# A hybrid decoder layer on eight cores: every engine's program re-sorted by modelled input times

## The chip, the cores and the metric
One Trainium2 chip, eight cores, one sample of the batch on each; the cores do not exchange data. The metric is device time in microseconds (us) of the slowest core. TensorE runs the matmuls, VectorE, ScalarE and GpSimd the rest, SyncE and GpSimd issue the transfers. In the profile they are PE, DVE, ACT, POOL and SP.

## The reference
Per sample, x is (2048, 1024):

```
h  = RMSNorm(x) * (1 + sc1) + sh1          # six modulation vectors from silu(c) @ W_ada
q, k, v, forget, xin, B, C = split(h @ W_in)
A  = softmax(rms(q) rms(k)^T / 8 + F[t] - F[s], causal) v      # 8 heads of 64, F = cumsum(log sigmoid)
Bc = B * causal_dwconv3(C * xin)           # 512 channels
x  = x + g1 * (concat(A, Bc) @ W_out)
h2 = RMSNorm(x) * (1 + sc2) + sh2
u  = causal_dwconv3(h2 @ W_up);  y = (silu(u_gate) * u_val) @ W_down     # D_FF 2816
x  = x + g2 * y
```

## The kernel before
The sequence is cut into 16 tiles of 128 rows and four chunks (`tc`) of 512. The stages, with their place in the profiled span of core 4:

- Prologue (0 to 69 us): eight panels of W_ada make shift and scale (`me`). Row tiles of x are loaded in two buffers `X[t % 2]`, normalised (`na`: Square, Ln, Exp on ACT, a multiply on DVE, which writes `XN`), transposed on PE (`nb`) and written scaled and shifted to `HT` (`ev`, 8 small DVE instructions, L778; tiles 1 and 3 on ACT).
- Projections of a chunk: `v` (four groups of 8 matmuls, L480), forget gate `fg`, K groups `qk 4..7`, conv groups `cx, cc, cb` (four times), Q groups `qk 0..3`. A K or Q group is copied out of PSUM by DVE (L815, into one of two buffers `QC`), squared by ACT (L650), summed per head by one matmul (`fin`, L515), turned into 1/rms by ACT (Ln L658, Exp L660, one of two buffers `RS`) and multiplied in by POOL for K (L974) or by DVE for Q (L827, L832). A `QC` buffer is free again when that multiply is done.
- Attention of the chunk before is woven into the projections of chunks 1 to 3, and attention of chunk 3 into the output projection (`oa`, `o`): items `s` (scores, L545), exp on ACT (L682), a mask on POOL, `p` (L561), and per head `e` (ACT, then DVE). During this PSUM banks 6 and 7 are all that projections, `fin`, `nb` and `mod` have.
- From 567 us the feed-forward in two halves of 1024 rows: 22 panels of W_up, each two `u` (gate and value, 16 matmuls, L578), and then 16 groups `y` of W_down (L595). A `u` is scaled by ACT (`u`, L711), in the second half given its two edge columns by POOL (L1020), and finished by two DVE instructions (L902, L905). ACT makes silu (L715), and the product goes to DVE (L919) or, for odd panels, POOL (L1045). A panel of W_up is loaded into one of three buffers by POOL (L943).

Order is all in one list, `SEQ`, written by `build_sequence()`. Every engine walks the same list and takes the units that concern it, so a unit's parts on PE, DVE, ACT, POOL and SP all hold one place: where `fin` stands for PE, there stand Ln and Exp for ACT and the multiply for DVE or POOL. `merge()` weaves attention into projections by hand-given weights. Engines are in order: whatever waits at the head of an engine's program holds all behind it. SP issues the loads of x at the place of `na`, with waits of its own:

```python
                if u[0] == "na" and u[1] + 2 < NT:
                    t = u[1]
                    sp.wait_ge(s["v_xn"], t + 1)
                    sp.wait_ge(s["a_ssq"], t + 1)
                    if t < 6:

                        sp.wait_ge(s[("d_ada6", "d_ada7", "d_wk", "d_wc0", "d_wc2", "d_wc3")[t]], 16)
                    sp.dma_start(out=X[t % 2], in_=Dm["x"][rows(t + 2), :]).then_inc(s["d_x%d" % (t % 2)], 16)
```

The weights come through POOL's queue in the order W_ada, `w_v`, `w_k`, `w_c` (four), `w_q`.

Of the kernel before, what the change touches and what calls it, by code (L numbers as in the profile page):

```python
# [13 lines left out]
NT = 16  # L14
# [18 lines left out]
    "v_set", "v_oh", "v_gqk", "v_me", "v_a1", "v_xn", "v_ev", "v_v", "v_f", "v_qc", "v_q", "v_conv", "v_md", "v_a2",  # L33
# [24 lines left out]
def merge(a, b, lead):  # L58

    wa, wb = sum(w for _, w in a), sum(w for _, w in b) * lead  # L60
    out, i, k, da, db = [], 0, 0, 0.0, 0.0
    while i < len(a) or k < len(b):
        if k == len(b) or (i < len(a) and da * wb <= db * wa):
            out.append(a[i][0])
            da += a[i][1]
            i += 1
        else:
            out.append(b[k][0])
            db += b[k][1]
            k += 1  # L70
    return out


# [14 lines left out]
MASKED = ordinals([("m", i) for i, it in enumerate(ITEMS) if it[2] == "m"])  # L88


def attention_units(tc):

    mine = [i for i, it in enumerate(ITEMS) if it[0] == tc]
    out = [(("s", mine[0]), 0.45), (("s", mine[1]), 0.45)]
    late = None
    for n, i in enumerate(mine):
        if n + 2 < len(mine):
            out.append((("s", mine[n + 2]), 0.45))
        out.append((("p", i), 0.45))
        if late is not None:  # L100
            out.append((("e", late), 0.0))
            late = None
        if i in GROUP_END:
            late = GROUP_OF[i]
    out.append((("e", late), 0.0))
    return out
# [7 lines left out]
def projection_units(tc, extra):  # L114

    main = [group(("v", 4 * tc + t4)) for t4 in range(4)] + [group(("fg", tc))]
    prev = None
    for n in (4, 5, 6, 7):
        main.append(group(("qk", tc, n)) + ([("fin", tc, prev)] if prev is not None else []))
        prev = n  # L120
    for j in range(4):
        main.append(group(("cx", tc, j)) + ([("fin", tc, prev)] if prev is not None else [])
                    + group(("cc", tc, j)) + group(("cb", tc, j)))
        prev = None
    for n in (0, 1, 2, 3):
        main.append(group(("qk", tc, n)) + ([("fin", tc, prev)] if prev is not None else []))
        prev = n
    main.append([("fin", tc, prev)])
    out = []
    for n, us in enumerate(main):  # L130
        out += [(u, 0.2 if u[0] == "fin" else 0.85) for u in us]
        out += [(u, {"nb": 0.6, "mod": 1.0, "g1": 0.9}.get(u[0], 0.0)) for u in extra.get(n, [])]
    return out


def build_sequence():
    seq = []
    norm_at = {0: 0, 1: 1, 2: 3, 3: 5}
    for i in range(8):
        seq.append(("me", i))  # L140
        for t in range(4):
            if norm_at[t] == i:
                seq.append(("na", t))
        if i >= 2 and i % 2 == 0 or i == 7:
            seq.append(("nb", {2: 0, 4: 1, 6: 2, 7: 3}[i]))
    seq.append(("na", 4))
    for t in range(4):
        seq.append(("ev", t))
    for tc in range(4):
        extra = {}  # L150
        if tc < 3:
            for k, n in enumerate((3, 7, 10, 14)):
                t = 4 * (tc + 1) + k
                extra[n] = [("nb", t), ("ev", t)] + ([("na", t + 1)] if t + 1 < NT else [])
# [9 lines left out]
        seq += merge(proj, attention_units(tc - 1), 1.1) if tc else [u for u, w in proj]  # L164
    outs = []

    def out_tile(t):
        return [(u, 0.85) for u in group(("oa", t)) + group(("o", t))]

    outs += out_tile(0) + out_tile(1)  # L170
    for t in range(12):
        if t < 8:
            outs.append((("na", 16 + t), 0.0))
        if t + 2 < 12:
            outs += out_tile(t + 2)
        if t == 5:
            outs.append((("pre",), 0.0))
        if t < 8:
            outs += [(("nb", 16 + t), 0.6), (("ev", 16 + t), 0.0)]
    seq += [("x5",)] + merge(outs, attention_units(3), 1.0)  # L180
    for hf in range(2):
        for j in range(NJ):
            idx = hf * NJ + j
            for n in (2 * idx, 2 * idx + 1):
                seq.append(("u", n))
                if n < 4:
                    seq += group(("oa", 12 + n)) + group(("o", 12 + n))
                if n in (8, 9):
                    seq.append(("g2", n - 8))
            if j >= 1:  # L190
                seq += [("si", idx - 1), ("gt", idx - 1)]
        idx = hf * NJ + NJ - 1
        seq += [("si", idx), ("gt", idx), ("yx", hf)]
        if hf == 0:
            seq.append(("edge",))
        seq += [("ya", hf, g) for g in range(4)]
        for g in range(16):
            seq += [("yb", hf, g) if g < 4 else ("y", hf, g), ("ye", hf, g)]
            if hf == 0 and g >= 3 and g <= 11:
# [1005 lines left out]
```

## Time and profile before

| | us |
|---|---|
| median of three runs | 1057.29 (1056.92 to 1057.74) |
| the profiled execution, whole | 1058.9 |
| its span on core 4, the slowest | 1057.4 |
| PE busy | 890.7 |
| DVE, ACT, POOL busy | 574.9, 465.7, 216.3 |

The span runs from the first to the last instruction of a core; the execution's own time lies 1.5 us above it. PE is the busiest engine by far, so what matters is where it is idle and where its granted clock is below full.

### The profile page before, as it was taken

Reading aid. Unit: us, or ns where it says so; the run is one execution under the profiler, and the core shown is the slowest. Engines: PE = TensorE matmul, PEld = TensorE weight load, DVE = VectorE, ACT = ScalarE, POOL = GpSimd, SP = SyncE. Lnnn points to the kernel's source line nnn. Section 1 sums busy time; section 2 is a strip of 40 time slices with the busy share of each in tenths; the row PEclk is TensorE's granted clock in tenths of the full one; section 3 lists DMA queues with packets and bytes.
Section 4 is the critical chain, followed back from the end, with each engine's and each line's share of the span. In section 5 each row is a group of like instructions: output and inputs, shape, how many; then the busy total and the mean of one; then the engine's idle time right before and its main releaser. Section 6 shows DMA issues by size and latency. Waiting matters only on the chain.

```text
span 1057.4 us, 15212 instructions; the slowest of 8 cores (1049.6 to 1057.4 us)
## 1 busy us (share of the span) xinstructions
PE 890.7 (84%) x4512; PEld 407.0 (38%) x4512; DVE 574.9 (54%) x886; ACT 465.7 (44%) x686; POOL 216.3 (20%) x289
## 2 busy tenths in 40 slices
PE   1146965868697878979999999999999999999998
PEld 1112422333243423424444444444444444444443
DVE  4144644455344433344453587788484677777432
ACT  2034335545565556758884344445220444444000
POOL 3002202311331126400010123333000132232000
PEclk9998989998789789969999999999999999999999
DMA  9994013332321012123365798677252433433142
GB/s 160 188 196 103 21 40 72 65 73 46 67 41 41 1 51 61 41 85 115 120 147 181 191 160 119 105 124 121 71 207 78 95 72 69 80 63 58 44 149 87
DMA packets 29311, 100.59 MB, mean 95 GB/s; under 512 B 3248, under 2 KB 4528, under 8 KB 28848
## 3 DMA queue, kind: packets, MB, share of 16 engines
q0 software_dynamic: 13968, 47.98, 28.2%
q1 hardware_dynamic: 15264, 51.64, 15.0%
q8 instruction: 40, 0.66, 0.2%
q14 instruction: 39, 0.32, 0.1%
HBM read 129.75 MB, written 16.78 MB: 139 GB/s over the span
## 4 chain that ended last, share of the span: by engine, by line
PE 58%; DMA 13%; ACT 9%; DVE 9%; issue 8%; POOL 2%; ACTq 1%; DVEq 0%; POOLq 0%; SPq 0%
PE ps L578 22%; PE ps L480 14%; PE ps L595 13%; DMA arena<-w_up 6%; DMA arena<-w_k 4%; PE ps L545 4%; PE ps L561 4%; ACT arena L682 2%; DVE arena L815 2%; DVE arena L778 2%; ACT arena L658 1%; DMA arena<-x 1%; ACT arena L619 1%; POOL arena L974 1%; ACT arena L711 1%
## 5 line engine op out<-in xcount | busy, mean ns | idle before, releaser
L480 PE MATMUL ps<-arena 128*128 128x512 bf16 x1056 | 285.6, 408 | 46.7 <-DVE arena L778 14.4
L578 PE MATMUL ps<-arena 128*128 128x512 bf16 x1408 | 307.2, 379 | 6.9 <-DMA arena<-w_up 6.9
L578 PEld LDWEIGHTS ps<-arena 128*128 128x128 bf16 x1408 | 136.8, 98 | 175.6 <-issue 13.8
L480 PEld LDWEIGHTS ps<-arena 128*128 128x128 bf16 x1056 | 104.7, 103 | 181.2 <-issue 88.6
L682 ACT ACTIVATE arena<-ps 128x1024 bf16<-128x1024 f32 (+2 forms) x160 | 140.5, 894 | 71.6 <-PE ps L545 68.0
L595 PE MATMUL ps<-arena 128*128 128x512 bf16 x704 | 153.6, 379 | 0.0
L902 DVE SCALAR_TENSOR_TENSOR arena<-ps,arena 128x1023 f32<-128x1023 f32 x88 | 112.6, 1279 | 73.5 <-ACT arena L711 37.6
L711 ACT ACTIVATE arena<-ps,arena 128x1024 f32<-128x1024 f32 x88 | 97.7, 1111 | 124.1 <-PE ps L578 62.5
L905 DVE SCALAR_TENSOR_TENSOR arena<-ps,arena 128x1022 f32<-128x1022 f32 x88 | 112.7, 1281 | 9.2
L595 PEld LDWEIGHTS ps<-arena 128*128 128x128 bf16 x704 | 68.5, 98 | 81.2
L545 PE MATMUL ps<-arena 128*128 128x512 bf16 (+1 forms) x320 | 90.2, 367 | 11.1 <-ACT arena L682 9.0
L561 PE MATMUL ps<-arena 128*128 128x512 bf16 (+1 forms) x320 | 87.7, 358 | 2.9 <-ACT arena L682 1.9
L991 POOL TENSOR_SCALAR_AFFINE_SELECT arena<-arena 128x256 bf16<-128x256 bf16 x64 | 28.2, 444 | 256.2 <-ACT arena L682 255.2
L619 ACT ACTIVATE arena<-arena 128x1024 bf16<-128x1024 f32 x32 | 33.7, 1055 | 81.8 <-DMA arena<-x 50.9
L778 DVE TENSOR_SCALAR arena<-ps,arena 128x128 bf16<-128x128 bf16 x240 | 62.9, 332 | 5.5 <-PE ps L504 5.4
L1045 POOL TENSOR_TENSOR arena<-arena 128x1024 bf16<-128x1024 f32 x20 | 47.2, 2362 | 86.3 <-ACT arena L715 69.4
L932 DVE TENSOR_TENSOR arena<-ps,arena 128x512 f32<-128x512 f32 x32 | 22.0, 688 | 68.8 <-PE ps L595 68.7
L974 POOL TENSOR_TENSOR arena<-arena 64x512 bf16<-64x512 f32 x32 | 40.4, 1262 | 89.4 <-ACT arena L660 88.1
L650 ACT ACTIVATE arena<-arena 128x512 bf16<-128x512 f32 x32 | 20.1, 630 | 85.4 <-DVE arena L815 80.1
L884 DVE TENSOR_TENSOR arena<-ps,arena 64x512 bf16<-64x512 f32 x32 | 22.0, 688 | 58.8 <-ACT arena L696 58.7
L757 DVE TENSOR_SCALAR arena<-arena 128x1024 bf16<-128x1024 f32 x32 | 25.0, 782 | 52.6 <-ACT arena L624 52.3
L710 ACT ACTIVATE arena<-ps 128x2 f32<-128x2 f32 x44 | 7.6, 172 | 96.2 <-PE ps L578 34.6
(83 smaller groups left out, 677.1 us busy)
## 6 DMA issues: line engine op xcount, KB each, us to landing
arena<-w_up POOLq DMA_DIRECT2D x44, 512.0 KB, 6.6
arena<-x SPq DMA_DIRECT2D x32, 512.0 KB, 5.0
arena<-w_ada POOLq DMA_DIRECT2D x24, 512.0 KB, 6.3
arena<-x1d SPq DMA_DIRECT2D x24, 512.0 KB, 4.7
x1d<-arena SPq DMA_DIRECT2D x16, 512.0 KB, 3.9
out<-arena SPq DMA_DIRECT2D x16, 512.0 KB, 2.7
arena<-w_down POOLq DMA_DIRECT2D x22, 256.0 KB, 10.5
arena<-w_out SPq DMA_DIRECT2D x8, 512.0 KB, 3.5
```

Source lines behind the costliest of these rows:

```text
L480: ins = pe.matmul(bank(BANK[u]), lhs, rhs, start=kc == 0, stop=kc == 7)
L545: ins = pe.matmul(P[:, off:off + n], KPAD[:, h, kb * 128:(kb + 1) * 128], QPAD[:, h, q0:512], start=True, stop=True)
L561: ins = pe.matmul(A[:, q0:512], VT[kb][:, h // 2, c0:c0 + 128], PT[i % 3][:, off:off + n], start=kb == 4 * tc, stop=i in GROUP_END and kb ...
L578: ins = pe.matmul(P[:, t2 * 512:(t2 + 1) * 512], UPAN[idx % 3][:, kc, gv * 128:(gv + 1) * 128], H2T[kc][:, hf * 1024 + t2 * 512:hf * 1024 ...
L595: ins = pe.matmul(bank(BANK["y", hf, g]), GT[j][:, t8 * 128:(t8 + 1) * 128], WDN[:, j, nh * 512:(nh + 1) * 512], start=j == 0, stop=j == N ...
L682: act.activation(out=PT[i % 3][:, 0:width], in_=bank(BANK[u], 2)[:, 0:width], func=AF.Exp).then_inc(s["a_p"], 1)
L711: act.activation(out=AC[n % 4], in_=P, func=AF.Copy, scale=pk["fcw"][:, 3 * cc + 2:3 * cc + 3]).then_inc(s["a_sc"], 1)
L778: dve.tensor_scalar(out=dst, in0=P[:, c * 128:(c + 1) * 128], scalar1=a[:, c:c + 1], scalar2=b, op0=ALU.mult, op1=ALU.add).then_inc(s["v_e ...
L902: dve.scalar_tensor_tensor(out=ac[:, 1:1024], in0=P[:, 0:1023], scalar=pk["fcw"][:, 3 * cc + 1:3 * cc + 2], in1=ac[:, 1:1024], op0=ALU.mul ...
L905: dve.scalar_tensor_tensor(out=ac[:, 2:1024], in0=P[:, 0:1022], scalar=pk["fcw"][:, 3 * cc:3 * cc + 1], in1=ac[:, 2:1024], op0=ALU.mult, o ...
L974: pool.tensor_tensor(out=KPAD[rows, h, tc * 512:(tc + 1) * 512], in0=QC[k % 2][rows, :], in1=RS[k % 2][rows, :], op=ALU.mult).then_inc(s[" ...
L1045: pool.tensor_tensor(out=GT[j], in0=AC[(2 * idx) % 4], in1=AC[(2 * idx + 1) % 4], op=ALU.mult).then_inc(s["p_gt"], 1)
```

## The change
The units are taken apart, and each part is a unit with a place of its own: `na` becomes `ns` (ACT) and `xn` (DVE and SP); `qk` has `qc` (DVE copy) and `sq` (ACT square); `fin` has `rl` (Ln, Exp) and `km` or `qm` (the multiply); the forget gate's DVE chain becomes `f1`, `f2`, `f3`; `cc` becomes `cz` and `ct`; `s` has `ex` and `mk`; `e` becomes `el` and `em`; `u` has `sc`, `ed` and `st`. `tensor_order()` writes PE's order, nearly as before (the last `fin` of a chunk goes behind the next chunk's first group), and `build_sequence()` adds up modelled costs along it and gives every part a time; the list is sorted by these. No arithmetic is changed. SP's waits for weights ahead of a load of x go, but for one.

```diff
+def cost(u):
+    if u[0] in ("s", "p"):
+        return sum(0.02 + n * 0.00042 for _, _, n, _ in ITEMS[u[1]][3])
+    return {"h": 0.86, "v": 0.86, "fg": 0.86, "qk": 0.86, ... "fin": 0.22,
+            "nb": 0.6, "mod": 0.6, "g1": 0.5, "g2": 0.5, "me": 0.6, "u": 3.43, ...}.get(u[0], 0.0)
...
 def projection_units(tc, extra):
...
-    main.append([("fin", tc, prev)])
+    if tc:
+        main[0] = main[0] + [("fin", tc - 1, 3)]
...
+    for t in range(4):
+        put((7.0, 9.0, 17.0, 21.0)[t], ("ns", t))
+        put((9.0, 11.0, 19.0, 23.0)[t], ("xn", t))
+        put((13.5, 17.5, 25.5, 29.5)[t], ("nb", t))
+        put(40.0 + t // 2, ("ea" if t % 2 else "ev", t))
+    now = 45.0
+    for u in tensor_order():
+        if u[0] == "na":
+            put(now, ("ns", u[1]))
+            put(now + 1.8, ("xn", u[1]))
+            continue
+        put(now, u)
+        now += cost(u)
...
+        elif u[0] == "qk":
+            put(now + 0.1, ("qc",) + key)
+            put(now + 0.9, ("sq",) + key)
+        elif u[0] == "fin":
+            put(now + 0.1, ("rl",) + key)
+            put(now + 1.5, ("km" if u[2] >= 4 else "qm",) + key)
...
+        elif u[0] == "u":
+            put(now + 0.1, ("sc",) + key)
+            put(now + 1.2, ("ed",) + key)
+            put(now + 1.3, ("st",) + key)
+            if u[1] % 2:
+                put(now + 0.6, ("si", u[1] // 2))
+                put(now + 3.95, ("gt", u[1] // 2))
...
+    return [u for _, _, u in sorted(timed)]
...
-                    if t < 6:
-                        sp.wait_ge(s[("d_ada6", "d_ada7", "d_wk", "d_wc0", "d_wc2", "d_wc3")[t]], 16)
+                    if t == 2:
+                        sp.wait_ge(s["d_wv"], 16)
```

DVE in the prologue, from the fourth W_ada panel to the first copies of `v`. L757 (L808 after) is the normalising multiply, L730, L731 and L742 (L781, L782, L793) serve the W_ada panels, L778 (L829) is `ev`, the write to `HT`. Before:

```order
24 L757 TENSOR_SCALAR arena<-arena 128x1024
31 L757 TENSOR_SCALAR arena<-arena 128x1024
38 L757 TENSOR_SCALAR arena<-arena 128x1024
39 L778 TENSOR_SCALAR arena<-ps,arena 128x128 x16
40 L782 CAST arena<-ps 128x4x2x64 x4
```

After:

```order
34 L781 CAST arena<-arena 32x2048
35 L782 CAST arena<-arena 32x512
36 L793 TENSOR_TENSOR arena<-ps,arena 128x2
37 L829 TENSOR_SCALAR arena<-ps,arena 128x128 x16
38 L833 CAST arena<-ps 128x4x2x64
39 L808 TENSOR_SCALAR arena<-arena 128x1024
40 L833 CAST arena<-ps 128x4x2x64 x3
```

The multiply of row tile 4 stood ahead of the writes to `HT` and now stands behind them and behind the first copy of `v`.

ACT in chunk 0's K groups: L650 (L701) is the square of a group, L658 and L660 (L709, L711) its Ln and Exp, L619 to L624 (L670 to L675) a row tile's statistics. Before:

```order
22 L643 ACTIVATE arena<-arena 128x512
23 L650 ACTIVATE arena<-arena 128x512 x2
24 L658 ACTIVATE arena<-ps,arena 128x512
25 L660 ACTIVATE arena<-arena 128x512
26 L650 ACTIVATE arena<-arena 128x512
27 L658 ACTIVATE arena<-ps,arena 128x512
28 L660 ACTIVATE arena<-arena 128x512
```

After:

```order
22 L694 ACTIVATE arena<-arena 128x512
23 L701 ACTIVATE arena<-arena 128x512
24 L709 ACTIVATE arena<-ps,arena 128x512
25 L711 ACTIVATE arena<-arena 128x512
26 L701 ACTIVATE arena<-arena 128x512
27 L709 ACTIVATE arena<-ps,arena 128x512
28 L711 ACTIVATE arena<-arena 128x512
29 L670 ACTIVATE arena<-arena 128x1024
30 L672 ACTIVATE arena<-arena 128x1
31 L675 ACTIVATE arena<-arena 128x1
32 L701 ACTIVATE arena<-arena 128x512
```

Before, the square of group n + 2 stands ahead of the Ln of group n + 1; now that Ln comes first.

POOL in the second half of the feed-forward, two panels' worth: L1020 (L1081) are the edge columns of one `u`, L943 (L1004) a load of a W_up panel, L1045 (L1106) the product of an odd panel. Before:

```order
149 L1020 TENSOR_TENSOR arena<-arena 128x2 x2
150 L943 DMA arena<-w_up 128x2048
151 L1020 TENSOR_TENSOR arena<-arena 128x2 x2
152 L943 DMA arena<-w_up 128x2048
153 L1045 TENSOR_TENSOR arena<-arena 128x1024
```

After:

```order
150 L1004 DMA arena<-w_up 128x2048
151 L1081 TENSOR_TENSOR arena<-arena 128x2 x2
152 L1004 DMA arena<-w_up 128x2048
153 L1081 TENSOR_TENSOR arena<-arena 128x2
154 L1106 TENSOR_TENSOR arena<-arena 128x1024
155 L1081 TENSOR_TENSOR arena<-arena 128x2
```

A panel's load no longer stands behind the edge columns of the following two `u`, and the product now stands ahead of the edge columns of the next panel's first `u`.

## Rows read from the trace of the kernel before
**Rows 1.** Windows by stage, core 4: busy us of each engine, granted clock:

```profile
core 4: us, PE busy (x) PEld busy (x) DVE busy (x) ACT busy (x) POOL busy (x), PEclk, DMA share, GB/s
69.00:144.00 75.00, 55.46 (x242) 24.37 (x243) 42.14 (x96) 29.08 (x59) 14.45 (x12) 0.90 0.35 76
144.00:460.00 316.00, 248.11 (x1342) 111.46 (x1340) 140.01 (x288) 179.89 (x272) 91.00 (x106) 0.89 0.22 48
460.00:567.00 107.00, 101.67 (x514) 46.98 (x515) 47.54 (x111) 82.74 (x115) 8.49 (x19) 0.95 0.48 140
816.00:977.00 161.00, 154.62 (x710) 68.30 (x709) 119.95 (x97) 68.32 (x65) 42.99 (x72) 1.00 0.39 73
```

**Rows 2.** Timeline of ACT and PE, prologue (start, us, instruction, idle before and releaser):

```profile
46.45 1.06 ACT L619 ACTIVATE arena<-arena 128x1024 bf16<-128x1024 f32 x1 [27.30 <-DMA arena<-x]
54.86 1.06 ACT L619 ACTIVATE arena<-arena 128x1024 bf16<-128x1024 f32 x1 [6.58 <-DMA arena<-x]
64.66 1.06 ACT L619 ACTIVATE arena<-arena 128x1024 bf16<-128x1024 f32 x1 [7.97 <-DMA arena<-x]
...
11.83 0.57 PE L493 MATMUL ps<-arena 128*128 128x1 bf16 x16 [11.83 <-DMA arena<-w_ada]
17.13 0.57 PE L493 MATMUL ps<-arena 128*128 128x1 bf16 x16 [4.73 <-DMA arena<-w_ada]
...
32.46 0.57 PE L493 MATMUL ps<-arena 128*128 128x1 bf16 x16 [2.41 <-DMA arena<-w_ada]
```

**Rows 3.** Issue of x tile 2; issue of w_v and its landing (ns, us):

```profile
L1071 SPq DMA_DIRECT2D arena<-x x1: 328/328/328, 32.3 to 32.3; - x1
...
L947 POOL DMA_DIRECT2D arena<-w_v x1: 596/596/596, 5.9 to 5.9; - x1
...
DMA to landing us min/median/max: 38.6/38.6/38.6
```

**Rows 4.** Timeline of PE, chunk 0:

```profile
69.69 9.35 PE L480 MATMUL ps<-arena 128*128 128x512 bf16 x32 [10.91 <-DVE arena L778]
...
88.69 0.59 PE L515 MATMUL ps<-arena 128*128 128x512 bf16 x1 [4.03 <-ACT arena L650]
...
128.95 0.58 PE L515 MATMUL ps<-arena 128*128 128x512 bf16 x1 [2.45 <-ACT arena L650]
...
142.93 0.58 PE L515 MATMUL ps<-arena 128*128 128x512 bf16 x1 [4.56 <-ACT arena L650]
```

**Rows 5.** Timeline of POOL, ACT and DVE, K groups of chunk 0:

```profile
91.00 2.60 POOL L974 TENSOR_TENSOR arena<-arena 64x512 bf16<-64x512 f32 x2 [38.11 <-ACT arena L660]
96.72 2.59 POOL L974 TENSOR_TENSOR arena<-arena 64x512 bf16<-64x512 f32 x2 [3.13 <-ACT arena L660]
...
94.59 0.63 ACT L650 ACTIVATE arena<-arena 128x512 bf16<-128x512 f32 x1 [3.80 <-DVE arena L815]
...
106.86 1.24 DVE L844 COPY arena<-arena 128x2 f32<-128x2 f32 x1
```

**Rows 6.** Waits of PE, chunks 1 to 3 (144 to 460 us): us, times, longest:

```profile
PE ps L515 <- DVE arena L778: 8.8, 3, 3.3
PE ps L480 <- DVE arena L859: 6.3, 2, 3.4
PE ps L545 <- ACT arena L682: 5.3, 5, 4.4
PE ps L515 <- ACT arena L650: 4.2, 2, 2.3
```

**Rows 7.** PE's projections by line, 144 to 567 us: busy, mean ns, idle before:

```profile
L480 PE MATMUL ps<-arena 128*128 128x512 bf16 x791 | 219.9, 408 | 35.7 <-ACT arena L658 12.1 <-DVE arena L815 9.2 <-DVE arena L859 6.3
```

**Rows 8.** Groups by line, second half's panels (816 to 977 us):

```profile
L902 DVE SCALAR_TENSOR_TENSOR arena<-ps,arena 128x1023 f32<-128x1023 f32 x43 | 55.0, 1280 | 35.8 <-POOL arena L1020 35.7
L1045 POOL TENSOR_TENSOR arena<-arena 128x1024 bf16<-128x1024 f32 x10 | 23.7, 2369 | 1.0 <-ACT arena L715 0.8
L919 DVE TENSOR_TENSOR arena<-arena 128x1024 bf16<-128x1024 f32 x10 | 12.2, 1215 | 0.0
```

More of the change, by code:

```diff
@@ L55, in ordinals @@
     return at
[L58 to L71, printed above, removed]
 ITEMS = []
@@ L116, in projection_units, with merge, tensor_order @@
     main = [group(("v", 4 * tc + t4)) for t4 in range(4)] + [group(("fg", tc))]
[L117 to L120, printed above, removed]
+    main += [group(("qk", tc, 4))]
+    main += [group(("qk", tc, n)) + [("fin", tc, n - 1)] for n in (5, 6, 7)]
     for j in range(4):
[L122 to L127, printed above, removed]
-    main.append([("fin", tc, prev)])
+        main.append(group(("cx", tc, j)) + ([("fin", tc, 7)] if j == 0 else []) + group(("cc", tc, j)) + group(("cb", tc, j)))
+    main += [group(("qk", tc, 0))]
+    main += [group(("qk", tc, n)) + [("fin", tc, n - 1)] for n in (1, 2, 3)]
+    if tc:
+        main[0] = main[0] + [("fin", tc - 1, 3)]
     out = []
     for n, us in enumerate(main):
-        out += [(u, 0.2 if u[0] == "fin" else 0.85) for u in us]
-        out += [(u, {"nb": 0.6, "mod": 1.0, "g1": 0.9}.get(u[0], 0.0)) for u in extra.get(n, [])]
-    return out
[L136 to L148, printed above, removed]
+        out += us + extra.get(n, [])
+    return out
+def merge(a, b, lead):
+    wa, wb = sum(cost(u) for u in a), sum(cost(u) for u in b) * lead
+    out, i, k, da, db = [], 0, 0, 0.0, 0.0
+    while i < len(a) or k < len(b):
+        if k == len(b) or (i < len(a) and da * wb <= db * wa):
+            out.append(a[i])
+            da += cost(a[i])
+            i += 1
+        else:
+            out.append(b[k])
+            db += cost(b[k])
+            k += 1
+    return out
+def tensor_order():
+    order = []
     for tc in range(4):
         extra = {}
+        if tc == 0:
+            extra[0] = [("na", 4)]
         if tc < 3:
@@ L194, in build_sequence @@
         if hf == 0:
-            seq.append(("edge",))
-        seq += [("ya", hf, g) for g in range(4)]
+            order.append(("edge",))
+        order += [("ya", hf, g) for g in range(4)]
         for g in range(16):
-            seq += [("yb", hf, g) if g < 4 else ("y", hf, g), ("ye", hf, g)]
-            if hf == 0 and g >= 3 and g <= 11:
+            order.append(("yb", hf, g) if g < 4 else ("y", hf, g))
+            if hf == 0 and 3 <= g <= 11:
                 if g < 11:
-                    seq.append(("na", 24 + g - 3))
+                    order.append(("na", 24 + g - 3))
@@ L758, in vector_program @@
                                       op0=ALU.mult).then_inc(s["v_xn"], 1)
[L759 removed]
+                elif u[0] == "ev":
                     t = u[1]
```

287 lines of the change are left out of this document (162 added, 125 removed).

## The prediction, made before the changed kernel ran

> **What bounds the kernel now.** I read the windows by stage first. PE is the engine to feed, and it is idle or slow almost only ahead of the feed-forward [rows 1]: 19.5 us idle in chunk 0 (69 to 144 us), 67.9 us in chunks 1 to 3 (316 us), 5.3 us in the output projection, 6.4 us in the second half's panels; the granted clock is 0.90, 0.89 and 0.95 of full speed in the first three. Before 69 us PE has next to nothing to do. The timeline of the prologue shows why: ACT stands idle until row tiles 2, 3 and 4 of x have landed, to 46.45, 54.86 and 64.66 us [rows 2]. Tile 2 was not issued until 32.3 us [rows 3], since SP waited for a W_ada panel, and the writes to `HT` stand behind tile 4, which no matmul of chunk 0 reads. So the first projection starts at 69.69 us [rows 4], though `w_v` had landed at 5.9 + 38.6 = 44.5 us [rows 3]. Inside chunk 0 PE waits at `fin` for ACT's square, up to 4.56 us a time [rows 4]: the square waits for DVE's copy, the copy for POOL's multiply of two groups back, while the Ln that the next multiply needs stands behind that square [rows 5]. In chunks 1 to 3 the list of PE's waits names the same kinds: a bank held by `ev`, by a modulation column or by a Ln, a square ahead of an exp [rows 6, 7]. In the second half PE waits for panels.
>
> **Front, -22 us.** With SP's waits gone, tiles 2 and 3 are issued at about 16 and 20 us. Alone a W_ada panel takes (32.46 - 17.13) / 5 = 3.1 us; beside a tile of x it took 17.13 - 11.83 = 5.3 us [rows 2]. A tile thus costs the stream 2.2 us. Before, about one of the two was moved ahead of `w_v`'s end; now both are. So `w_v` lands at 44.5 + 2.2, near 47 us, all else (four tiles, the eight panels) is there, and the first projection starts near 47.5: 22 us earlier. The transfers are not fewer; they are still at the limit until all weights are in, and this moves only what PE waits for.
>
> **What x gives back, +8 us.** Tiles 4 and 5 are now issued together when `w_v` has landed. Tiles 2 and 3, also two in flight beside large weights, were ready at 46.45 and 54.86 for an issue at 32.3 [rows 2, 3]: 22.6 us for both. By that tile 5 comes at 69 or 70 us, and on ACT its statistics stand ahead of the forget gate and the first square. I put some 5 us from there to the first `fin`: about 74.5 us against 88.69 [rows 4]. So 14 of the 22 us survive. Bounds: tile 5 early enough to cost nothing (the full 22), or another 5 us later.
>
> **Chunk 0's K and Q groups, -12 us.** Multiplies of K groups start 96.72 - 91.00 = 5.7 us apart [rows 5]. With Ln ahead of the next square, only the buffer's own loop is left: multiply ends at 93.60, square ends at 95.22 (1.6 us), `fin` to multiply took 91.00 - 88.69 = 2.3 us [rows 4, 5], multiply 2.6: 6.5 us for two groups, 3.3 each. Three steps save 7 us at most; a tile's statistics still stand between, so I take 5. The Q groups' `fin` ran from 128.95 to 142.93 [rows 4], 14 us. Now chunk 1 starts behind the third `fin`, two steps of about 3.6 us: 7 us saved. The conv groups keep their one buffer `XS` and their pace: nothing. Together chunk 1 starts 14 + 5 + 7 = 26 us earlier, near 118.
>
> **Chunks 1 to 3, -30 us.** From the list of PE's waits I take, as freed by the new places: of the 8.8 us behind `ev` (L778) 6, since `ev` of a chunk's last tile no longer stands behind the Q multiply; all 6.3 behind the modulation column (L859), which now stands ahead of the forget chain; of the 5.3 behind exp 3.5; the 4.2 of the last `fin` of a chunk, which has moved [rows 6]; and half of the 12.1 and 9.2 us behind Ln and the copy, 10.6 [rows 7]. That is 30.6 of 67.9. Bounds: 10 (only the moved `fin` and the column) and 50.
>
> **Clock, -10 us.** A granted clock of 0.89 over 316 us is 35 us of lost clock, at a PE that was busy 248 of 316 us some 27 us of work [rows 1]; the mean matmul there is 408 ns [rows 7]. The low stretches stand behind stalls. If 45% of these go, 12 us come back; I take 10, in bounds of 0 and 18.
>
> **Second half, -5 us.** A panel's load is no longer behind the edge columns, so PE's 6.4 us idle [rows 1] can go. But POOL's product now stands ahead of the next panel's edge columns, and DVE waits for those. The loop for two panels: four `u` of 2 x 1.28 plus 0.1 on DVE, one product of 1.22 there, 2.37 for one on POOL some 0.3 for edge columns and hand-overs beside [rows 8]: 14.7 us, against 154.62 / 11 = 14.05 us for PE [rows 1]. Over ten pairs that is 6.5 us of lag, of which the four PSUM buffers of `u` hide three `u` less one's finishing time, some 6. I take 5 of the 6.4 as gained, bounds 0 and 6.4.
>
> **A cost, +4 us.** DVE now works while POOL multiplies. A copy of two elements took 1.24 us while POOL's multiply ran, about the length of one such multiply, 1.3 us [rows 5]: DVE was held. The parts of the forget chain now stand between K groups, three such instructions in four chunks: 12 x 1.3 = 15 us if all were held and on the path, nothing if DVE waits there for POOL anyway, as its copies do. I take 4. (GPSIMD Engine Reference, section Key points, of the Trainium skill says that GpSimd shares its SBUF interfaces with VectorE, with contention for VectorE instructions in a two-port mode or with two SBUF inputs. By that rule the halves of the chain moved into POOL's multiplies are what suffers, and the sum would be 11 us higher; the row agrees that a hold exists.)
>
> **Sum.** -26 - 30 - 10 - 5 + 4 = -67 us (the -26 is front, give-back and chunk 0). The profiled execution took 1058.9 us, 1.5 above its span and 1.6 above the median shown, so 992 for it and 990 for a median. I say 990.
>
> **Rivals.**
> - *The waits only change their name in chunks 1 to 3.* Two PSUM banks, two `QC`, one `XS` remain, and ACT is busy 180 of 316 us there [rows 1]; a freed place may only bring the next wait. For it: PE's waits are many and short, 1 to 3 us. Against: several are plainly behind foreign work. Then chunks 1 to 3 give their lower bound of 10 and the clock nothing: -26 - 10 - 5 + 4 = -37, about 1020 us. Chance 0.2.
> - *The stalls mostly go.* Chunks 1 to 3 give 50 us and the clock 18, x gives back less: -30 - 50 - 18 - 6 = -104, about 953. Chance 0.15.
> - *Front without gain.* Tile 5 comes so late (over 85 us) that K groups start as before: only rows 2 speak for slow x beside weights, 22.6 us for two tiles is what they show. The total is then -67 + 14: 1004. Chance 0.07.
> - *The change does not do what it says:* the places are by a model whose matmul is always at the full clock; where PE is slower, parts stand as they did. It falls together with the first rival.
> - *Slower.* DVE and POOL in the panels: the product ahead of the edge columns closes a loop over DVE and POOL. It costs next to nothing until two panels take well over 14.05 us. To undo all gains it would need 67 us in eleven pairs, 6 more on each: 20 us where the rows add up to 14.7. Only a POOL product of over 7 us instead of 2.37 does that; then about 1060 or more. Chance 0.03.
>
> **How the numbers follow.** My forecast has 0.55, the first rival 0.2, the second 0.15, the third 0.07, slower 0.03. The range is to leave out 2 in 10 and reaches into both neighbours: 955 to 1028. A measurement of this kernel tells about 0.2%, 2 us, from no change. All cases but the last are well below: faster 0.95, same 0.02, slower 0.03.
>
> **What would show it.** First projection near 47.5 us and ACT's fifth and sixth row tile near 61 and 70; K multiplies 3.3 us apart; first scores near 118; PE idle in chunks 1 to 3 near 38 us with a clock above 0.93; in the second half no wait for `w_up`, DVE waiting for POOL's edge columns, PE idle about 1 to 3 us. The prediction fails if tile 5 is late, if new waits of PE behind ACT or DVE in chunks 1 to 3 sum to over 55 us, or if the panels fall behind PE.

## The result, and the profile after

The changed kernel takes 990.59 us (median of four runs, 988.64 to 991.94) against 1057.39 us of the kernel before beside it (1056.92 to 1057.74): a ratio of 0.9367, 95% interval 0.935 to 0.9384, 66.8 us faster. The profiled execution took 991.0 us with a span of 989.4 us on core 1, the slowest. Where executions of an experiment were disturbed by a lower clock on part of the chip, the ratio leaves the clearly disturbed ones out, and the profiled execution is given as its time.

The first view is again the windows by stage, now of core 1 and cut, to within 1 us, at the same instructions as [rows 1]: first projection, first scores, first `oa` stage, second half's panels.

```profile
core 1: us, PE busy (x) PEld busy (x) DVE busy (x) ACT busy (x) POOL busy (x), PEclk, DMA share, GB/s
47.00:118.60 71.60, 54.31 (x243) 24.12 (x244) 39.43 (x85) 26.39 (x50) 14.45 (x12) 0.93 0.67 139
118.60:397.50 278.90, 235.57 (x1346) 109.57 (x1344) 146.69 (x291) 182.96 (x277) 91.94 (x106) 0.94 0.25 55
397.50:502.00 104.50, 98.82 (x512) 45.78 (x510) 47.56 (x111) 81.57 (x114) 8.33 (x19) 0.98 0.47 146
752.00:909.00 157.00, 153.68 (x711) 68.83 (x708) 117.10 (x95) 66.53 (x64) 45.01 (x71) 1.00 0.41 74
```

The second row holds the bulk: chunks 1 to 3 take 278.9 us instead of 316; PE is idle there 43.3 us instead of 67.9, and busy 12.5 us less at a granted clock of 0.94 instead of 0.89. The timeline of PE in chunk 0 gives the front (compare [rows 4]):

```profile
47.39 8.63 PE L531 MATMUL ps<-arena 128*128 128x512 bf16 x32 [8.06 <-DMA arena<-w_v]
...
71.99 0.59 PE L566 MATMUL ps<-arena 128*128 128x512 bf16 x1 [3.45 <-ACT arena L701]
...
83.62 0.38 PE L566 MATMUL ps<-arena 128*128 128x512 bf16 x1 [0.98 <-ACT arena L701]
...
109.99 0.38 PE L566 MATMUL ps<-arena 128*128 128x512 bf16 x1 [3.10 <-ACT arena L701]
...
118.70 0.54 PE L596 MATMUL ps<-arena 128*128 128x512 bf16 x2
```

The first projection now waits for `w_v` and nothing else. ACT's row tiles, which set it before [rows 2], come from the timeline of ACT: tiles 2 and 3 at 25.87 and 30.82 us, tiles 4 and 5 (issued with `w_v`'s landing) here, and behind them the first square of K:

```profile
58.35 1.06 ACT L670 ACTIVATE arena<-arena 128x1024 bf16<-128x1024 f32 x1 [11.61 <-DMA arena<-x]
65.16 1.06 ACT L670 ACTIVATE arena<-arena 128x1024 bf16<-128x1024 f32 x1 [4.97 <-DMA arena<-x]
...
71.11 0.63 ACT L701 ACTIVATE arena<-arena 128x512 bf16<-128x512 f32 x1 [2.68 <-DVE arena L871]
```

The list of PE's waits in chunks 1 to 3 (us, times, longest), to be read beside [rows 6]:

```profile
PE ps L531 <- DVE arena L871: 13.6, 11, 2.2
PE ps L555 <- DVE arena L871: 5.9, 4, 2.8
PE ps L574 <- DVE arena L871: 4.1, 3, 2.8
PE ps L531 <- ACT arena L709: 3.9, 4, 1.8
PE ps L566 <- ACT arena L701: 3.2, 3, 1.3
PE ps L531 <- ACT arena L692: 3.0, 1, 3.0
...
PE ps L596 <- ACT arena L733: 1.3, 2, 1.1
```

L871 is DVE's copy of a K or Q group out of PSUM (L815 before), L709 the Ln (L658), L701 the square (L650), L733 the exp (L682). The waits of `fin` behind `ev` (8.8 us) and those behind the modulation column (6.3 us) are all but gone; those behind the copy are the largest now.

Starts of the stages, from the timelines of core 4 before and core 1 after:

| us | before | after | gap to the stage ahead |
|---|---|---|---|
| first projection | 69.7 | 47.4 | -22.3 |
| first K `fin` | 88.7 | 72.0 | +5.6 |
| last K `fin` of chunk 0 | 101.5 | 83.6 | -1.2 |
| first Q `fin` | 128.9 | 110.0 | -1.0 |
| first scores | 145.0 | 118.7 | -7.4 |
| first W_up panel | 566.9 | 501.9 | -38.7 |
| first half's down projection | 735.1 | 669.5 | -0.6 |
| second half's panels | 816.4 | 752.5 | +1.7 |
| second half's down projection | 976.5 | 908.6 | -4.0 |
| end | 1057.4 | 989.4 | -0.1 |

The two columns are the slowest core of each kernel. From the first scores to the first W_up panel, the stretch with the largest gain, core 1 itself took 418.4 us before and takes 383.2 us now: 35.2 us less, against 38.7 from core 4 to core 1.

### The profile page after: what moved, and what is told of

Read it like the earlier page. It is cut to its first block, busy times and chain, and to the rows that moved or that the text cites. A ratio compares the mean times of both kernels' runs of the same rounds, so it can differ in the third digit from the quotient of the medians.

```text
span 989.4 us, 15240 instructions; the slowest of 8 cores (983.8 to 989.4 us)
## 1 busy us (share of the span) xinstructions
PE 873.1 (88%) x4512; PEld 404.2 (41%) x4512; DVE 582.2 (59%) x886; ACT 466.7 (47%) x686; POOL 219.4 (22%) x289
## 4 chain that ended last, share of the span: by engine, by line
PE 65%; DVE 11%; issue 8%; DMA 7%; ACT 6%; POOL 2%; DVEq 0%; ACTq 0%; SPq 0%; POOLq 0%
PE ps L629 22%; PE ps L531 17%; PE ps L646 14%; PE ps L596 5%; PE ps L612 5%; DMA arena<-w_v 4%; DVE arena L963 3%; DMA arena<-x 2%; DVE arena L966 2%; DVE arena L829 1%; ACT arena L733 1%; DVE arena L871 1%; ACT arena L670 1%; PE ps L555 1%; POOL arena L1035 1%
## 5 line engine op out<-in xcount | busy, mean ns | idle before, releaser
L629 PE MATMUL ps<-arena 128*128 128x512 bf16 x1408 | 305.8, 379 | 2.5 <-DVE arena L966 2.5
L531 PE MATMUL ps<-arena 128*128 128x512 bf16 x1056 | 276.4, 398 | 35.1 <-DVE arena L871 13.6
L629 PEld LDWEIGHTS ps<-arena 128*128 128x128 bf16 x1408 | 137.4, 98 | 169.2 <-issue 4.6
L733 ACT ACTIVATE arena<-ps 128x1024 bf16<-128x1024 f32 (+2 forms) x160 | 140.7, 894 | 64.6 <-PE ps L596 61.0
L531 PEld LDWEIGHTS ps<-arena 128*128 128x128 bf16 x1056 | 102.6, 101 | 166.6 <-issue 67.8
L646 PE MATMUL ps<-arena 128*128 128x512 bf16 x704 | 153.6, 379 | 0.8 <-DVE arena L966 0.8
L646 PEld LDWEIGHTS ps<-arena 128*128 128x128 bf16 x704 | 68.5, 98 | 82.2 <-issue 1.3
L596 PE MATMUL ps<-arena 128*128 128x512 bf16 (+1 forms) x320 | 86.4, 354 | 7.0 <-ACT arena L733 6.7
L612 PE MATMUL ps<-arena 128*128 128x512 bf16 (+1 forms) x320 | 85.1, 349 | 0.1
L766 ACT ACTIVATE arena<-arena 128x1024 f32<-128x1024 f32 x44 | 46.5, 1057 | 75.8 <-DVE arena L966 75.3
L670 ACT ACTIVATE arena<-arena 128x1024 bf16<-128x1024 f32 x32 | 33.7, 1052 | 72.0 <-DMA arena<-x 35.2
L829 DVE TENSOR_SCALAR arena<-ps,arena 128x128 bf16<-128x128 bf16 x240 | 63.0, 334 | 7.6 <-PE ps L555 7.1
L1106 POOL TENSOR_TENSOR arena<-arena 128x1024 bf16<-128x1024 f32 x20 | 47.0, 2350 | 77.8 <-DVE arena L966 77.8
L1004 POOL DMA_DIRECT2D arena<-w_up x44 | 25.0, 569 | 105.1 <-PE ps L629 102.5
L596 PEld LDWEIGHTS ps<-arena 128*128 128x128 bf16 x320 | 29.8, 99 | 41.9 <-issue 15.7
```

The lines of the kernel that those rows point to most:

```text
L531: ins = pe.matmul(bank(BANK[u]), lhs, rhs, start=kc == 0, stop=kc == 7)
L596: ins = pe.matmul(P[:, off:off + n], KPAD[:, h, kb * 128:(kb + 1) * 128], QPAD[:, h, q0:512], start=True, stop=True)
L612: ins = pe.matmul(A[:, q0:512], VT[kb][:, h // 2, c0:c0 + 128], PT[i % 3][:, off:off + n], start=kb == 4 * tc, stop=i in GROUP_END and kb ...
L629: ins = pe.matmul(P[:, t2 * 512:(t2 + 1) * 512], UPAN[idx % 3][:, kc, gv * 128:(gv + 1) * 128], H2T[kc][:, hf * 1024 + t2 * 512:hf * 1024 ...
L646: ins = pe.matmul(bank(BANK["y", hf, g]), GT[j][:, t8 * 128:(t8 + 1) * 128], WDN[:, j, nh * 512:(nh + 1) * 512], start=j == 0, stop=j == N ...
L733: act.activation(out=PT[i % 3][:, 0:width], in_=bank(BANK["s", i], 2)[:, 0:width], func=AF.Exp).then_inc(s["a_p"], 1)
```

## The experiments

The theory: the gain is the sum of two parts that stand apart, SP's freed loads (some 14 us) and the places of the parts on ACT, DVE and POOL (the rest, most of it from K and Q groups and the waits they pass on). The main rival: only one of them carries it, and the other's gain is taken back by the next wait.

**The kernel before with the new loads alone.** Row tile 4's statistics also move behind the first projection group; nothing is split.

```
-    seq.append(("na", 4))
+        if tc == 0:
+            extra[0] = [("na", 4)]
...
-                    if t < 6:
-                        sp.wait_ge(s[("d_ada6", "d_ada7", "d_wk", "d_wc0", "d_wc2", "d_wc3")[t]], 16)
+                    if t == 2:
+                        sp.wait_ge(s["d_wv"], 16)
```

> The kernel before, with the sync queue's new waits (only the third held-back row tile waits for w_v, nothing else) and row tile 4's statistics put behind the first projection group; no step is split and no order changed besides. Theory A (the prediction's: the first projection comes 22 us sooner, but row tiles 4 and 5 are issued at w_v and stand ahead of K's first parts on ScalarE, so part is given back): first projection at 47.5, first K scaling near 74, first scores near 130, 1043 (1041 to 1045). Rival B (all of the 22 us passes through): 1035. Rival C (the later row tiles take it all back): 1055 to 1057.

Measured: the profiled execution 1041.98 us, median of seven 1048.14; ratio 0.9902 (0.9867 to 0.9937). The timeline of PE, core 4:

```profile
46.78 9.27 PE L481 MATMUL ps<-arena 128*128 128x512 bf16 x32 [7.19 <-DMA arena<-w_v]
73.08 0.59 PE L516 MATMUL ps<-arena 128*128 128x512 bf16 x1 [4.31 <-ACT arena L651]
```

First scores at 129.4 us. Three executions took 1042.0 to 1043.7 us and fit theory A; four took 1048.1 to 1053.6, so the median misses its 1041 to 1045, and the whole gain is known only as 5 to 16 us. The places in the trace fit: 23 us come free at the first projection, 15.6 of them are left at the first scores. From the first projection to the first K `fin` it is 26.3 us for 19.0 before, so late row tiles take back 7.3 us here, where nothing is split.

**The change with the old waits of SP.**

```
-                    if t == 2:
-                        sp.wait_ge(s["d_wv"], 16)
+                    if t < 6:
+                        sp.wait_ge(s[("d_ada6", "d_ada7", "d_wk", "d_wc0", "d_wc2", "d_wc3")[t]], 16)
```

> The changed kernel with the old waits of SP ahead of the loads of x (a weight each for tiles 2 to 7); all places in the order as changed. My theory: what counts is row tile 5, whose statistics stand ahead of the first square; it was ready at about 71 us under the old waits and at 65 now, so chunk 1 starts some 5 us later and the kernel takes about 996 us. Rival: what counts is the start of the first projection, which moves from 47 to about 59 us; then about 1002 us. A second rival, that the loads do not matter and only the places do: 991.

Measured: 1002.58 us, ratio 0.9456 (0.9426 to 0.9485), first projection at 66.1 us, first scores at 128.5. My own number missed. The rival's time fits, though the first projection starts 7 us later than its 59; the loads are worth 12 us in the changed kernel. The timeline of DVE shows what I had left out:

```profile
55.48 0.75 DVE L808 TENSOR_SCALAR arena<-arena 128x1024 bf16<-128x1024 f32 x1 [4.91 <-ACT arena L675]
56.27 1.22 DVE L781 CAST arena<-arena 32x2048 bf16<-32x2048 f32 x1
...
61.70 1.21 DVE L781 CAST arena<-arena 32x2048 bf16<-32x2048 f32 x1
...
63.72 4.13 DVE L829 TENSOR_SCALAR arena<-ps,arena 128x128 bf16<-128x128 bf16 x16 [0.18 <-DVE arena L793]
```

The new order puts row tile 3's cast ahead of the work for four W_ada panels. With a late tile the panels' work is late too, 7 us of it ahead of `ev`. So the new order needs the new loads: neither is free of the other.

**The same, with the casts of row tiles 2 and 3 behind that work,** to test this reading:

```
-        put((9.0, 11.0, 19.0, 23.0)[t], ("xn", t))
-        put((13.5, 17.5, 25.5, 29.5)[t], ("nb", t))
+        put((9.0, 11.0, 38.3, 38.7)[t], ("xn", t))
+        put((13.5, 17.5, 38.5, 38.9)[t], ("nb", t))
```

> e1_old_load_waits (the old waits of the sync queue for the held-back row tiles; first projection at 66.1 us, 1002.6) with the cast and the transposes of row tiles 2 and 3 put behind the constant rows of the last W_ada panels on VectorE and TensorE, so that a late row tile does not hold those up. Theory A (in e1 the late row tile 3, cast at 55.5 us, stood ahead of four panels of 1.9 us each, 7.5 us in all): first projection near 59 to 61 us, 995 to 998. Rival B (the row tile's own way through transposes and evictions is what the first projection waits for, or the later tiles 4 and 5 decide): first projection at 64 to 66 us, or 1001 to 1003 whatever it does.

Measured: 1000.0 us (996.64 to 1000.9), ratio 0.944 (0.9422 to 0.9457). The first projection starts at 59.9 us, as the theory has it; of these 6.2 us, 3.9 are left at the first K `fin`, 2.7 at the first scores and 2.6 in the time. The place is shown, the time is not: 1000.0 misses the 995 to 998 of theory A and lies nearer its rival's 1001 to 1003. ACT's timeline shows tile 5's statistics at 71.6 us ahead of the forget gate and the first square, so the row tiles behind are the likely reason for the rest; no run tests that.

**All parts of a unit at one place again,** in projections, attention and output projection: each offset behind a unit's end in `build_sequence()` is 0 there, the panels keep theirs. PE's order stays that of the change.

```
-            put(now + 0.9, ("sq",) + key)
+            put(now, ("sq",) + key)
...
-            put(now + 1.5, ("km" if u[2] >= 4 else "qm",) + key)
+            put(now, ("km" if u[2] >= 4 else "qm",) + key)
```

> The changed kernel with every part of a unit at its unit's own place again in chunks 0 to 3 and the output projection (copy, square, Ln, multiply, forget chain, conv, exp, mask, head end); the prologue, the loads, the moved last fin of a chunk and the panels stay as changed. My theory: the places of the parts carry the 12 us of chunk 0's K and Q groups and most of the 38 us of chunks 1 to 3, so about 1030 us. Rival: the moved fin and the loads carry most of it, the waits only change their name: at most 1005.

**From there, the parts of K and Q groups (`qc`, `sq`, `rl`, `km`, `qm`) at their places again.**

> The changed kernel with all parts of a step of the projections, the chunks and the attention put at the end of their step (as in e2_parts_together, first scores at 126.9 us, first w_up panel at 539.5 us, 1026), except those of the K and Q normalisation: the PSUM copy qc, the square sq, the reciprocal root rl and the scaling km/qm stand at their modelled times again. Theory A (the K and Q groups carry the chunk 0 term, and most of the rest is spread over exp, forget and conv parts): first scores back near 119, half of the 27 us between the two in chunks 1 to 3 given back, so 1006 to 1012. Theory B (what matters is that the exps and forget parts are not behind others, the K and Q parts count only in chunk 0): 1016 to 1020.

**From there instead, the forget gate's parts (`fe`, `f1`, `f2`, `f3`) alone at their places again.**

> The changed kernel with all parts of a step of the projections, the chunks and the attention put at the end of their step (as in e2_parts_together: 412.6 us from the first scores to the first w_up panel, 1024.7 us on core 1), except those of the forget gate (its exp, the scan and the two pieces behind it), which stand at their modelled times again. Theory A (e5_norm_parts_apart gave back 23 us of the 29 there, so the forget gate's parts carry at most the other 6, over three groups): 404 to 412 us in that stretch, 1018 to 1026. Rival B (any of the splits loosens the queues as much as another, the K and Q parts were not special): 390 to 398 us, 1000 to 1010.

Measured, together first: the profiled execution 1026.24, ratio 0.9709 (0.966 to 0.9758). K and Q apart: the profiled execution 998.11 and median 1006.14, ratio 0.9498 (0.9457 to 0.9538). Forget gate apart: 1022.71, ratio 0.9649 (0.9629 to 0.9668). The windows from the first scores to the first W_up panel, core 1 of each, in this order:

```profile
126.90:539.50 412.60, 342.51 (x1854) 157.21 (x1853) 191.87 (x404) 263.65 (x389) 99.59 (x125) 0.93 0.30 74
```

```profile
120.20:509.80 389.60, 334.86 (x1854) 155.98 (x1853) 188.20 (x400) 264.37 (x389) 98.65 (x125) 0.96 0.31 79
```

```profile
123.50:531.30 407.80, 339.36 (x1855) 156.58 (x1854) 190.79 (x403) 263.71 (x389) 99.50 (x125) 0.94 0.30 75
```

The changed kernel needs 383.2 us here and the kernel before 418.4, on this core. Of the 29.4 us that the split is worth, the K and Q parts alone give 23.0 and the forget gate's 4.8. The medians of all eight cores are 413.3, 387.9 and 410.2 us, 380.5 for the change: K and Q give 25.4 of 32.9, while the forget gate's 3.1 lie within what cores differ by (407.8 to 414.3 us against 411.6 to 416.4 with all parts together). The kernel with the parts together is still 5.8 us faster here than the kernel before. The new loads alone do not bring that (420.4 us on core 4 for 421.9); PE's new order, the moved last `fin` in it, is left, and no run tests that apart. The engines' work is the same to a few us; PE idle goes 70.1, 54.7, 68.4, and its busy time follows the clock. With K and Q apart first scores come at 120.2 us, against 126.9 and 118.7, so chunk 0's term is mostly theirs too. For the K and Q kernel I had expected half of the loss back; it gave four fifths.

The list of PE's waits in the first of these windows, with the parts together, is needed further down:

```profile
PE ps L531 <- DVE arena L871: 14.0, 10, 3.3
PE ps L531 <- ACT arena L709: 10.6, 9, 2.3
...
PE ps L555 <- DVE arena L871: 7.4, 4, 2.2
...
PE ps L574 <- DVE arena L871: 5.1, 3, 3.8
```

**The panels of W_up in the old order** (product and loads one panel later, edge columns ahead):

```
-            put(now + 0.1, ("sc",) + key)
-            put(now + 1.2, ("ed",) + key)
-            put(now + 1.3, ("st",) + key)
+            put(now, ("sc",) + key, ("ed",) + key, ("st",) + key)
+            if u[1] % 2 and u[1] // 2 % NJ:
+                put(now, ("si", u[1] // 2 - 1), ("gt", u[1] // 2 - 1))
```

> The changed kernel with the panels of both halves in the old order (silu, product and the next panel's load one panel later, edge columns ahead of all). My theory: 4 to 5 us slower, 995, with PE waiting for w_up again in the second half. Rival: the panels' gain is chance of the cores; 991.

Measured: 992.26 in the profiled execution (994.58, 997.0 and 1003.42 in three others), ratio 0.9403 (0.9361 to 0.9444). That interval overlaps the change's, so the whole time does not settle whether the panels' order matters. The trace does: the second half's panels take 158.0 us there on core 1, against 156.1, and the wait that the change had removed is back, in the list of PE's waits of that stretch:

```profile
PE ps L628 <- DMA arena<-w_up: 3.4, 10, 0.6
```

Over the eight cores this wait is 3.1 to 6.2 us, and 4.2 to 6.8 in the kernel before. In the changed kernel that stretch has instead the wait for DVE, and DVE's own for POOL's edge columns:

```profile
PE ps L629 <- DVE arena L966: 2.5, 4, 1.0
```

```profile
DVE arena L963 <- POOL arena L1081: 32.5, 13, 3.8
```

**POOL's product 0.8 us later,** behind the next panel's first edge columns:

```
-                put(now + 3.95, ("gt", u[1] // 2))
+                put(now + (4.75 if u[1] // 2 % NJ % 2 and u[1] // 2 % NJ < NJ - 1 else 3.95), ("gt", u[1] // 2))
```

> The changed kernel with POOL's product of an odd panel behind the next panel's first edge columns instead of ahead of them (modelled time 4.75 instead of 3.95 us); the early load stays. My theory: the loop over DVE and POOL of 14.7 us for two panels opens, PE's last 2.5 us of waits for DVE in the second half go and the panels there take 152 to 153 us instead of 156: 987 to 988. Rival: DVE itself is the limit (four u of 2.67 and a product of 1.2 are 11.9 us of 13.8) or the loop's lag is hidden: no change, 991.

Measured: 985.81 in the profiled execution, 982.93 and 983.87 in two others; ratio 0.9318 (0.9262 to 0.9374). The windows row of the second half's panels:

```profile
749.60:901.60 152.00, 152.00 (x706) 68.89 (x705) 123.25 (x98) 70.42 (x65) 50.83 (x72) 1.00 0.43 77
```

PE is never idle there: 704 matmuls of 0.216 us. The loop over DVE and POOL was the whole rest of this stretch, 4.1 us of 156.1, and it is gone with one changed number. The intervals of the two ratios overlap, and the whole time fell by 5 to 8 us where I had expected 3 to 4; the stretch is what shows the cause.

**Row tiles 4 and 5 later in chunk 0,** behind the K groups' start:

```
-            extra[0] = [("na", 4)]
+            extra[5] = [("na", 4)]
...
-            for k, n in enumerate((3, 7, 10, 14)):
+            for k, n in enumerate((3, 7, 10, 14) if tc else (6, 8, 10, 14)):
```

> The changed kernel, with row tile 4's statistics moved from behind the first projection group to behind the first K group of chunk 0, and the transposes of row tiles 4 and 5 from behind groups 3 and 7 to behind groups 6 and 8, so that ScalarE does not stand waiting for these late row tiles ahead of K's square. Theory A (row tiles 4 and 5 at 58 and 65 us are what K waits for): first K scaling at 63 to 65 us rather than 72, and 980 to 984. Rival B (K then waits for its weights or for the cycle of its own parts, or the later transposes cost what is gained): 988 to 992, no change.

Measured: 984.09 us (982.25 to 984.95), ratio 0.9302 (0.9278 to 0.9326). PE's `fin` of K in the timeline, first and last:

```profile
62.46 0.38 PE L566 MATMUL ps<-arena 128*128 128x512 bf16 x1 [1.77 <-ACT arena L701]
...
75.71 0.38 PE L566 MATMUL ps<-arena 128*128 128x512 bf16 x1 [2.50 <-ACT arena L701]
```

The first K `fin` comes 9.5 us earlier and the last 7.9, first scores 7.6: what x gave back was real, and the two late tiles were its cause. They held up the first K `fin` in two ways, which this run moves together. One is ACT, where tile 5's statistics stand ahead of the forget gate: 1.8 us, from 65.1 us, where PE is through with the gate's group, to 66.9 us, where ACT reads it. The other and larger one is in PE's own order, the transposes of tile 4 ahead of the forget gate and the K groups; in the changed kernel they waited for that tile's cast:

```profile
61.36 1.01 PE L555 MATMUL ps<-arena 128*128 128x128 bf16 x8 [5.35 <-DVE arena L808]
```

**Both last edits together,** in two runs on different chips:

> The edit of e7_rows_later together with that of e4_pool_product_later (GpSimd's product modelled 0.8 us later). If both gains are real and in different stretches they add: e4 gave 5 to 7 us, so 974 to 979 with theory A of e7, and 983 to 986 with its rival B.

> e8_rows_and_product_later once more, beside e13_late_casts_at_once on the same chip, as its base: 978 to 983 as before (ratio 0.926 to 0.931 to the kernel before), 83 us in the first half's down projection.

Measured: 981.67 us, ratio 0.9284 (0.9259 to 0.9308), and 981.09, ratio 0.9257 (0.9224 to 0.9291). By the ratios of the single edits a sum would be 0.9367 - 0.0049 - 0.0065 = 0.9253; the second run fits that, the first is 3 us short. In microseconds both medians miss my 974 to 979; the repeat lies within the 978 to 983 expected of it.

**The casts of the first half's down projection at once.** This stretch had become 1.7 us longer, a thing that the prediction did not name. In the changed kernel PE waits there 3.1 us, for 1.3 before, for `xn`, which the change puts 1.8 us behind its statistics and so behind DVE's adds of the output:

```profile
PE ps L555 <- DVE arena L808: 3.1, 2, 1.7
```

```
-            put(now + 1.8, ("xn", u[1]))
+            put(now + (1.8 if u[1] < 24 else 0.0), ("xn", u[1]))
```

> e8_rows_and_product_later with VectorE's cast of the row tiles 24 to 31 (those of the first half's down projection) at its statistics' modelled time instead of 1.8 us behind. Theory A (in the changed kernel the transposes there wait 3.1 us for these casts, which stand behind the output columns' adds; in e5_norm_parts_apart, with the casts at once, PE waited for nothing there): the stretch from the first down projection to the 45th w_up panel falls from 83.0 to 80 us, the time by 2 to 3 us below the same kernel without the edit on the same chip. Rival B (the casts then wait at the head of VectorE's queue for late rows, and the adds behind them are late): 83 us or more in that stretch, no gain.

Measured: 977.08 to 978.28 in four executions, where the same kernel without the edit took 978.79 to 983.84 in five on the same chip (medians of these 977.7 and 980.7); ratio to the kernel before 0.9228 (0.9197 to 0.9259). The windows row of the stretch:

```profile
659.00:738.70 79.70, 79.70 (x417) 37.94 (x416) 46.74 (x107) 16.56 (x36) 1.75 (x5) 1.00 0.38 119
```

79.7 us, all of it busy, against 83.0 in the changed kernel. PE's waits there, 3.8 us without the edit, are gone. This is the fastest version, at a ratio of 0.9228 for 0.9367 of the change: 13 to 15 us, for a few numbers in the order.

## Why the prediction was right, and where it was not

**Front, -22.** Right: 47.39 us, `w_v` landed at 5.9 + 41.1 = 47.0. With the loads alone it is the same.

**What x gives back, +8.** That the late row tiles cost this is shown by the kernel with later row tiles. The size was 7.3 us with the loads alone and 5.6 net in the changed kernel. Tile 5 was ready at 65.2 us, where I had 69 or 70 from the landings of tiles 2 and 3 [rows 2, 3]; why it was faster was not tested. The path was only half right: I named ACT alone, and PE's 5.35 us at the transposes of tile 4 were not in the sum.

**Chunk 0's K and Q groups, -12.** Q was right (-7.4 for -7). K failed: I took 5.7 us between two multiplies [rows 5] for the pace of all. The four `fin` before lay only 12.8 us apart in all, 4.3 a step, and are now 11.6. POOL's multiplies after, from its timeline:

```profile
74.29 2.59 POOL L1035 TENSOR_TENSOR arena<-arena 64x512 bf16<-64x512 f32 x2 [33.35 <-ACT arena L711]
78.13 2.59 POOL L1035 TENSOR_TENSOR arena<-arena 64x512 bf16<-64x512 f32 x2 [1.24 <-ACT arena L711]
82.71 2.60 POOL L1035 TENSOR_TENSOR arena<-arena 64x512 bf16<-64x512 f32 x2 [1.99 <-DVE arena L871]
85.81 2.60 POOL L1035 TENSOR_TENSOR arena<-arena 64x512 bf16<-64x512 f32 x2 [0.50 <-ACT arena L711]
```

They are 3.8, 4.6 and 3.1 us apart: only the last step reaches the 3.3 us of the buffer's own loop. Between the others stand a row tile's evictions, cast and statistics. So K gave 1.2 us and the conv stretch 1.0, not 5. The two misses, x and K, nearly cancel, so it is luck in part that the first scores came at 118.7 for a forecast of 118.

**Chunks 1 to 3, -30, and the cost, +4.** The step of freed waits was mis-sized: together with the output projection PE's idle time fell by 24.2 us (67.9 + 5.3 to 43.3 + 5.7) for a net forecast of 26. By its items: `ev` and modulation column went as said (8.8 and 6.3 us to under 1); exp from 5.3 to 1.3; Ln from 12.1 to 3.9. Two items failed. The moved last `fin` was to give 4.2 us, but PE still waits 3.2 us at `fin` for the square. And the copy: I had counted half of its 9.2 us [rows 7] as gain. With two more kinds of wait behind it in the list of before, from 144 to 460 us,

```profile
PE ps L523 <- DVE arena L815: 2.7, 3, 1.4
PE ps L504 <- DVE arena L815: 2.5, 3, 1.0
```

it was 14.4 us in all, and is now 13.6 + 5.9 + 4.1 = 23.6. It rose on every one of the eight cores. It looks as if the freed Ln had let the loop of the two `QC` buffers become the next limit, since in DVE's lines from 118.6 to 502 us the copy waits 18.0 us for POOL's multiply, for 11.8 before:

```profile
L871 DVE COPY arena<-ps 128x512 f32<-128x512 f32 x25 | 17.2, 687 | 33.7 <-POOL arena L1035 18.0 <-PE ps L531 15.4 <-DVE arena L887 0.2
```

Two figures speak against it. The 11.8 us are those of core 4; over the eight cores the copy's wait for POOL was 11.8 to 20.8 us before (20.8 on core 1) and is 13.1 to 19.5 now. And with the parts together, where Ln still costs 10.6 us, PE's waits behind the copy are already 14.0 + 7.4 + 5.1 = 26.5 us. So they did not come with the freed Ln. Nor do they come with the earlier loads: the kernel before with the new loads alone has 16.0 us of them in chunks 1 to 3 (core 4). What is left is what the kernel with the parts together shares with the change besides, above all PE's new order, and the split took some 3 us of the waits away again. What in that order raises them was not tested.

To this extent the rival "the waits only change their name" was at work: 9.2 us of new waits behind the copy stand against the 30 of the forecast, though not by way of the freed places. That the split itself carries most of the term is shown by the kernel with the parts together, and that K and Q parts are four fifths of it by the two behind it.

The cost was looked for in the wrong instructions, and it was not on PE's path. DVE's busy time over chunks 1 to 3 rose from 140.0 to 146.7 us for the same work. The forget chain was held less than before: its longest instruction took 1504 ns on average before and 965 after. What is new is in the conv groups. Of their 24 longer instructions in chunks 1 to 3 (L911 and L914) three took 2.65 us, and the others about 0.75. Here are the three with the next one, and then what POOL ran at these times, the scaling of W_out (L1066):

```profile
352.46 2.65 DVE L914 SCALAR_TENSOR_TENSOR arena<-arena 128x512 f32<-128x512 f32 x1
...
360.33 2.66 DVE L911 SCALAR_TENSOR_TENSOR arena<-arena 128x512 f32<-128x512 f32 x1
...
370.05 2.65 DVE L911 SCALAR_TENSOR_TENSOR arena<-arena 128x512 f32<-128x512 f32 x1
372.81 0.75 DVE L914 SCALAR_TENSOR_TENSOR arena<-arena 128x512 f32<-128x512 f32 x1
```

```profile
351.74 2.83 POOL L1066 TENSOR_TENSOR arena<-arena 128x1024 bf16<-128x1024 f32 x1
...
359.92 2.52 POOL L1066 TENSOR_TENSOR arena<-arena 128x1024 bf16<-128x1024 f32 x1
...
369.64 2.51 POOL L1066 TENSOR_TENSOR arena<-arena 128x1024 bf16<-128x1024 f32 x1
```

Each of the three ends 0.5 us after POOL's instruction. In the kernel before one instruction of the forget chain was held in the same way (2.65 us at 376.61 us, beside POOL's at 376.20). Together the three are 5.7 us more of busy time. The conv groups' copies of two elements add some 1.2 us each where they meet a K multiply (at 253.62 and 349.46 us). PE's timeline shows no wait from 251 to 264 us and from 346 to 374 us, so these holds cost PE nothing: of the forecast's +4 us nothing is seen. With the parts together, or only those of K and Q apart, no conv instruction of this kind took over 0.82 us.

**Clock, -10.** PE's busy time fell by 15.4 us from first scores to the panels (349.8 to 334.4), with the granted clock at 0.94 and 0.98 for 0.89 and 0.95. Inside the bounds of 0 and 18, mis-sized by 5. It follows the stalls: in the three kernels above, the one with the least idle time also has the highest clock. That stalls cause the lower clock was not tested apart.

**Second half, -5.** Panels gave 4.0 us. Both halves of the argument are shown: the wait for W_up gone (and back with the old order), a lag of 3.3 us idle for the 1 to 3 forecast, and the lag gone with the product moved. The old order gave back only 1.9 of the 4.0 us, with 3.4 us of waits where the kernel before had 6.4; why its loads were less late is not known. The prediction's loop of 14.7 us adds up to 14.5 by its own terms (10.6 + 1.2 + 2.4 + 0.3), which would make the lag over ten pairs some 5 us instead of 6.5.

**Not foreseen:** +1.7 us in the first half's down projection. The stages add up to -22.3 + 5.6 - 1.2 - 1.0 - 7.4 - 38.7 - 0.6 + 1.7 - 4.0 - 0.1 = -68.0 us, the difference of the two spans. Of the rivals, the slower one had a real loop over DVE and POOL, at a price of about 4 us, not 67; "front without gain" falls with a first K `fin` at 72 us.

## What to carry to other kernels

When engines take their programs in order, place each engine's part of a step by when its inputs arrive, and put first what a buffer's release hangs on; here four fifths of that gain came from one kind of step, the one with five hand-overs. Such an order is right only for the arrival times it was made with: take the loads away and a late tile's cast holds up work that used to pass it. Take a pace from all steps of a series, not from the first two. Before a grown wait is put down to what the change freed, look for it in the version that has the change without the freed part, and look at more than one core: here the waits behind the copy were there before Ln was freed, and a wait that seemed to grow from 11.8 to 18.0 us was already 20.8 us on another core. And an instruction that is held costs only where the path to the busiest engine runs through it.

## What the runs showed of the hardware

- A VectorE instruction can take three and a half times its usual time while GpSimd works: three of 24 `scalar_tensor_tensor` of 128x512 took 2.65 us, the others about 0.75, and each of the three ended 0.5 us after the GpSimd product of 128x1024 beside it (2.5 to 2.8 us). A copy of two elements took 1.24 us beside GpSimd's K multiplies (1.26 us each), and 0.17 us elsewhere. GPSIMD Engine Reference, Key points, of the Trainium skill says that contention falls on VectorE instructions with two SBUF inputs; the three are of that kind and agree. The copy has one input and would be the page's other case, a two-port mode; no run here tells.
- Two 512 KB row tiles issued together at 47.1 and 47.6 us beside the weights' stream were ready at 58.2 and 65.0 us, 11 and 17 us each; the median over the 14 loads of row tiles from that line is 7.1 us in the same trace, the shortest 3.5 us.
